# A decoder step with a mixture of experts: other buffers and another order for past values and input columns, and two experts scattered in one product

**Trace summary.** One profiled execution on the slowest core, in us unless ns is written; L12 is line 12 of the kernel. 1 busy time (PEld: TensorE's weight loads), 2 busy tenths in 40 slices (PEclk: granted clock), 3 DMA queues, 4 the chain that ended last, 5 costly groups with the idle time before them and its releaser, 6 DMA issues.

```text
span 1311.2 us, 16129 instructions
## 1 busy us (share of the span) xinstructions
PE 1256.5 (96%) x6658; PEld 532.0 (41%) x6658; DVE 409.3 (31%) x661; ACT 220.4 (17%) x464; POOL 26.5 (2%) x45
## 2 busy tenths in 40 slices
PE   6998988999999999999999999999999999999997
PEld 3467753455553333333333333333333333333332
DVE  1237951343442332222322222332222222222223
ACT  2116562224220110001110000110000011100000
POOL 0002310000000000000000000000000000000000
PEclk9989998999889999999999999999999999999999
DMA  9354069653969999999999999999999999999994
GB/s 346 133 181 180 2 234 395 257 200 101 405 234 395 429 427 427 427 427 427 429 427 427 428 428 427 428 427 427 428 427 426 430 427 427 428 427 426 429 427 181
DMA packets 54562, 470.78 MB, mean 359 GB/s; under 512 B 6321, under 2 KB 6577, under 8 KB 27876
## 3 DMA queue, kind: packets, MB, share of 16 engines
q1 hardware_dynamic: 52724, 463.69, 85.5%
q0 software_dynamic: 1776, 6.14, 1.4%
HBM read 463.94 MB, written 5.88 MB: 358 GB/s over the span
## 4 chain that ended last, share of the span: by engine, by line
PE 68%; DMA 19%; DVE 8%; ACT 2%; SPq 1%; issue 1%; DVEq 0%; ACTq 0%
PE PS L1121 25%; PE PS L1192 14%; DMA params<-in_w_gate_up 6%; PE PS L1100 6%; DMA arena<-in_w_gate_up 6%; DMA ring<-in_w_gate_up 6%; PE PS L432 4%; PE PS L461 3%; DVE arena L1853 2%; PE PS L816 2%; PE PS L777 2%; DVE arena L1851 1%; DVE arena L1848 1%; PE PS L1180 1%; ACT arena L2236 1%; PE PS L738 1%
## 5 line engine op out<-in xcount | busy, mean ns | idle before, releaser
L1121 PE MATMUL PS<-ring,arena 128*64 128x512 f32 x1376 | 312.2, 596 | 4.7 <-DMA ring<-in_w_gate_up 4.5
L1833 DVE TENSOR_TENSOR X<-X,PS 128x1024 f32<-128x1024 f32 (+1 forms) x99 | 120.3, 1217 | 538.9 <-PE PS L1100 538.9
L1121 PEld LDWEIGHTS PS<-ring,arena 128*64 128x64 f32 x1376 | 93.6, 136 | 212.6 <-issue 186.3
L1192 PE MATMUL PS<-ring,params 128*64 128x512 f32 x688 | 154.7, 597 | 0.0
L1121 PE MATMUL PS<-arena 128*64 128x512 f32 x496 | 113.3, 596 | 3.3 <-DMA arena<-in_w_gate_up 3.2
L1100 PE MATMUL PS<-arena 64*128 64x512 f32 x396 | 111.2, 640 | 0.9 <-ACT arena L2246 0.9
L2236 ACT ACTIVATE arena<-arena 128x512 f32<-128x512 f32 x32 | 20.1, 629 | 533.6 <-DVE arena L1848 533.6
L1192 PEld LDWEIGHTS PS<-ring,params 128*64 128x64 f32 x688 | 46.5, 137 | 104.3 <-issue 104.3
L1121 PEld LDWEIGHTS PS<-arena 128*64 128x64 f32 x496 | 34.0, 137 | 78.5 <-issue 68.1
L1848 DVE TENSOR_SCALAR arena<-PS 128x512 f32<-128x512 f32 x32 | 22.1, 692 | 134.3 <-PE PS L1121 134.3
L1145 PE MATMUL PS<-arena 128*128 128x256 f32 x256 | 63.8, 392 | 0.0
(11 more groups left out here) (342 smaller groups left out, 1107.7 us busy)
## 6 DMA issues: line engine op xcount, KB each, us to landing
ring<-in_w_gate_up SPq DMA_DIRECT2D x86, 2048.0 KB, 30.5
ring<-in_w_down SPq DMA_DIRECT2D x43, 2048.0 KB, 32.9
arena<-in_w_gate_up SPq DMA_DIRECT2D x31, 2048.0 KB, 32.4
arena<-in_w_down SPq DMA_DIRECT2D x11, 2048.0 KB, 31.2
params<-in_w_gate_up SPq DMA_DIRECT2D x11, 2048.0 KB, 31.3
params<-in_w_down SPq DMA_DIRECT2D x10, 2048.0 KB, 32.6
ring<-in_w_in SPq DMA_DIRECT2D x6, 2048.0 KB, 17.5
ring<-in_cache_win_k SPq DMA_DIRECT2D x4, 2048.0 KB, 8.8
```

The source lines that it names most:

```text
L1121: last = mm(PS[64 * half:64 * half + 64, GU_BANKS[nb], :], XT[i // GROUP][:, k, i % GROUP, :], w[:, k % 2, c:c + 512], start=False, stop=k ...
L1192: last = mm(PS[64 * half:64 * half + 64, DOWN, :], AT[:, k % 4, 64 * (k // 4):64 * (k // 4) + 64], w[:, k % 4, half * 512:(half + 1) * 512 ...
L1833: v.tensor_tensor(x, x, PS[0:n, b:b + 2, :], ALU.add).then_inc(sem("scatter_added"), 1)
```

**Starting point.**

- median of three runs: 1313.47 us
- profiled execution, its own time: 1313.37 us
- its span in the profile: 1311.2 us
- TensorE busy: 1256.5 us (96%)
- VectorE busy: 409.3 us (31%)
- ScalarE busy: 220.4 us (17%)
- HBM read: 463.94 MB, 358 GB/s over the span

**Computes.**

```python
def dilated_attention_sample(q, k, v, k_past, v_past):
    k_all = jnp.concatenate([k_past.astype(jnp.float32), k], axis=1)
    v_all = jnp.concatenate([v_past.astype(jnp.float32), v], axis=1)
    return combine_by_denominator([dilated_gather_sample(q, k_all, v_all, n_buf, w, d) for w, d in DILATIONS])
...
    def expert_block(args):
        xe, e = args
        gu = xe @ w_gate_up[e] + b_gate_up[e]
        g = jnp.minimum(gu[:, 0::2], SWIGLU_LIMIT)
        u = jnp.clip(gu[:, 1::2], -SWIGLU_LIMIT, SWIGLU_LIMIT)
        act = (u + 1.0) * (g * jax.nn.sigmoid(SWIGLU_ALPHA * g))
        return act @ w_down[e] + b_down[e]

    yb = lax.map(expert_block, (xb, block_e))
    out = jnp.zeros((n_tok, d), jnp.float32).at[row_tok].add(yb.reshape(n_rows, d) * row_w[:, None])
```

**Patch.** The loads of X's second tile, the sample rows and the convolution state go behind the first weights, and the transposes of the second tile go into the first product. V0 takes slot 4 before Vold, and K3 goes to slot 2, behind Vold. ScalarE copies eight more turned keys before it takes the root, and calls Exp once ahead of its use. In the experts, SW's two halves belong to two successive experts, YB is 1024 wide, and the scatter is done at even experts only, with 128 instead of 64 partitions; the copy of YB becomes two copies of 64 partitions. The table of what is spread to both halves shrinks to one half.

```diff
-         ("K3", 4, 1, "scores_s_ready", 2), ("V0", 2, 1, "att_rows_ready", 1), ("V1", 3, 1, "att_rows_ready", 1),
-         ("Vold", 0, NB, "att_rows_ready", 2), ("V2", 1, 1, "att_rows_ready", 2), ("V3", 5, 1, "att_rows_ready", 2),
-         ("wout0", 4, 1, "mixed_ready", 5), ("wout1", 2, 1, "mixed_ready", 5), ("wmk", 3, 1, "mkv_ready", 2),
+         ("V0", 4, 1, "att_rows_ready", 1), ("Vold", 0, NB, "att_rows_ready", 2), ("K3", 2, 1, "scores_s_ready", 2),
+         ("V1", 3, 1, "att_rows_ready", 1), ("V2", 1, 1, "att_rows_ready", 2), ("V3", 5, 1, "att_rows_ready", 2),
+         ("wout0", 2, 1, "mixed_ready", 5), ("wout1", 4, 1, "mixed_ready", 5), ("wmk", 3, 1, "mkv_ready", 2),
...
-            transpose_rows(XN, (0, 1), 0)
+            transpose_rows(XN, (0,), 0)
...
                     for k in range(KT):
+                        if g == 0 and t == 0 and k == 6:
+                            transpose_rows(XN, (1,), 0)
                         last = mm(PS[:, 2 * g + t, :], hT[:, k, t * P:(t + 1) * P], w[:, k, :],
...
             def scatter(t, banks):
+                n = ROWS[t]
                 for half in range(2):
-                    r = slice(64 * half, 64 * half + 64)
-                    last = mm(PS[:, banks[half], :], SW[r, t * P:(t + 1) * P], YB[r, :],
+                    last = mm(PS[0:n, banks[half], :], SW[:, COL0[t]:COL0[t] + n], YB[:, half * 512:(half + 1) * 512],
                               start=True, stop=True)
...
                     if k == 1:
                         pe.wait_ge(sem("y_rows_ready"), it + 1)
+                    if k == 1 and e % 2 == 0:
                         pe.wait_ge(sem("sw_ready"), q + 1)
                         pe.wait_ge(sem("scatter_added"), 3 * q + 1)
                         scatter(0, SCATTER)
-                    elif k == 4:
+                    elif k == 4 and e % 2 == 0:
                         pe.wait_ge(sem("scatter_added"), 3 * q + 2)
                         scatter(1, SCATTER)
...
-                for half in range(2):
-                    spread(POST, POS_BANK, half)
+                spread(POST, POS_BANK, e % 2)
...
-                pe.wait_ge(sem("scatter_added"), 3 * q + 3)
-                scatter(2, SCATTER)
+                if e % 2 == 0:
+                    pe.wait_ge(sem("scatter_added"), 3 * q + 3)
+                    scatter(2, SCATTER)
...
             norm_rows(X, 0)
+            keep_columns(0, "norm_mix", (0,))
             norm_rows(X, 1)
-            keep_columns(0, "norm_mix", (0,))
...
-                for t in range(2):
-                    dve.wait_ge(sem("scattered"), 3 * q + t + 1)
-                    add_scattered(t, SCATTER[0])
+                if i % 2 == 0:
+                    for t in range(2):
+                        dve.wait_ge(sem("scattered"), 3 * q + t + 1)
+                        add_scattered(t, SCATTER[0])
...
-            keep_keys(10, 12)
+            keep_keys(10, 20)
             act.wait_ge(sem("y_gated"), 3)
             square_y(2)
             act.wait_ge(sem("y_squared"), 3)
             root(RS, SSQ, 512)
-            keep_keys(12, 22)
+            s.activation(sm(6, 1), cst("eps"), ACT.Exp)
+            keep_keys(20, 22)
...
-                s.copy(YB, PS[:, DOWN, :]).then_inc(sem("y_rows_ready"), 1)
+                for half in range(2):
+                    ins = s.copy(YB[own, half * 512:(half + 1) * 512], PS[64 * half:64 * half + 64, DOWN, :])
+                ins.then_inc(sem("y_rows_ready"), 1)
...
-            sp.dma_start(X[:, 1, :], a["x_prompt"][0, P:SEQ]).then_inc(sem("x_loaded"), 16)
-            sp.dma_start(X[0:NTS, 2, :], a["x_sample"].rearrange("b t d -> (b t) d")).then_inc(sem("x_loaded"), 16)
-            sp.dma_start(SC[0:24], a["state_conv"].rearrange("l b i c -> (l b i) c")).then_inc(sem("state_conv_loaded"), 16)
...
                 if u == 0:
+                    sp.dma_start(X[:, 1, :], a["x_prompt"][0, P:SEQ]).then_inc(sem("x_loaded"), 16)
+                    sp.dma_start(X[0:NTS, 2, :], a["x_sample"].rearrange("b t d -> (b t) d")).then_inc(sem("x_loaded"), 16)
+                    sp.dma_start(SC[0:24], a["state_conv"].rearrange("l b i c -> (l b i) c")
+                                 ).then_inc(sem("state_conv_loaded"), 16)
```

More of the change, by code:

```diff
@@ L55 @@
          ("K1", 3, 1, "scores_s_ready", 1), ("scratch", 4, 0, "y_carried_ready", 2), ("K2", 5, 1, "scores_s_ready", 2),
-         ("K3", 4, 1, "scores_s_ready", 2), ("V0", 2, 1, "att_rows_ready", 1), ("V1", 3, 1, "att_rows_ready", 1),
-         ("Vold", 0, NB, "att_rows_ready", 2), ("V2", 1, 1, "att_rows_ready", 2), ("V3", 5, 1, "att_rows_ready", 2),
-         ("wout0", 4, 1, "mixed_ready", 5), ("wout1", 2, 1, "mixed_ready", 5), ("wmk", 3, 1, "mkv_ready", 2),
+         ("V0", 4, 1, "att_rows_ready", 1), ("Vold", 0, NB, "att_rows_ready", 2), ("K3", 2, 1, "scores_s_ready", 2),
+         ("V1", 3, 1, "att_rows_ready", 1), ("V2", 1, 1, "att_rows_ready", 2), ("V3", 5, 1, "att_rows_ready", 2),
+         ("wout0", 2, 1, "mixed_ready", 5), ("wout1", 4, 1, "mixed_ready", 5), ("wmk", 3, 1, "mkv_ready", 2),
          ("wmv", 0, 1, "mkv_ready", 4), ("wmq", 1, 1, "mq_ready", 3), ("wmo", 5, 1, "mixed_ready", 10),
-         ("mem0", 4, 2, "att_rows_ready", 3), ("mem1", 2, 2, "att_rows_ready", 3),
+         ("mem0", 2, 2, "att_rows_ready", 3), ("mem1", 4, 2, "att_rows_ready", 3),
          ("mem2", 3, 2, "att_rows_ready", 4), ("mem3", 1, 2, "att_rows_ready", 4)]
@@ L310, in build, with gathered_pair @@
         GWT = X[96:128, 2, NTOK:2 * NTOK]
[L311 to L322, removed]
+        YB = ar(9472, D)
+        XT = [[ar(10752 + 256 * k, GROUP, SLOTS) for k in range(6)] + [ar(5120, GROUP, SLOTS), ar(10496, GROUP, SLOTS)],
+              [ar(3072 + 256 * k, GROUP, SLOTS) for k in range(KT)]]
+        def gathered_pair(g, j):
+            if g == 0 and j == 3:
+                return ar(5120, 2, 10496 - 5120)[:, :, 0:256]
+            return ar((10752, 3072)[g] + 512 * j, 2, 256)
+        SEL = ar(12288, 3, GROUP, SLOTS)
+        GW = ar(13060, 3, NE)
+        MSK = ar(13156, 3, NE)
+        LG = ar(13252, 3, NE)
+        OH4 = ar(13348, 3, TOPK, NE)
+        G1 = ar(13060, 2, SLOTS * 4)
+        U1 = ar(13572, 2, SLOTS * 4)
+        SG = ar(14084, 2, SLOTS * 4)
+        AC = ar(13060, 512)
         EROW = pr(WDT0, SLOTS)
@@ L327, in build @@
         AT = pr(SPARE2 + UNIT, 4, P)
-        GWR = pr(SPARE2 + UNIT + 4 * P, NTOK)
-        assert SPARE2 + UNIT >= MIX0 and SPARE2 + UNIT + 4 * P + NTOK <= WDT0
+        SW = pr(SPARE2 + UNIT + 4 * P, NTOK)
+        GWR = pr(SPARE2 + UNIT + 4 * P + NTOK, NTOK)
+        assert SPARE2 + UNIT >= MIX0 + 4 * NTOK and SPARE2 + UNIT + 4 * P + 2 * NTOK <= WDT0
+        PAIRS = NE // 2
         WEIGHTS = [ring[:, 0], ring[:, 4], ring[:, 2], ring[:, 3], ring[:, 1], ar(14724, UNIT), ar(5376, UNIT),
@@ L1120, in expert @@
                         c = half * 1024 + nb * 512
-                        last = mm(PS[64 * half:64 * half + 64, GU_BANKS[nb], :], XT[i // GROUP][:, k, i % GROUP, :],
+                        last = mm(PS[64 * half:64 * half + 64, GU_BANKS[nb], :], XT[i // GROUP][k][:, i % GROUP, :],
                                   w[:, k % 2, c:c + 512],
@@ L1169, in expert @@
                     sample_rows(0, half)
-                for half in range(2):
-                    spread(POST, POS_BANK, half)
+                spread(POST, POS_BANK, e % 2)
                 for half in range(2):
                     sample_rows(1, half)
-                for half in range(2):
-                    last = spread(GWT, GW_BANK, half)
+                last = spread(GWT, GW_BANK, e % 2)
                 last.then_inc(sem("side_done"), 1)
@@ L1203, in _ @@
                 for e in range(NE):
-                    expert(r, e, r * NE + e, r * (NE + 1) + e, r * NE + 4 * (e // GROUP + 1), r * groups + e // GROUP)
+                    expert(r, e, r * NE + e, r * (PAIRS + 1) + e // 2, r * NE + 4 * (e // GROUP + 1), r * groups + e // GROUP)
                 pe.wait_ge(sem("xt_ready"), r * NE + NE + 4)
-                pe.wait_ge(sem("sw_ready"), r * (NE + 1) + NE + 1)
+                pe.wait_ge(sem("sw_ready"), r * (PAIRS + 1) + PAIRS + 1)
                 pe.wait_ge(sem("y_rows_ready"), r * NE + NE + 1)
-                pe.wait_ge(sem("scatter_added"), 3 * (r * (NE + 1) + NE) + 1)
+                pe.wait_ge(sem("scatter_added"), 3 * (r * (PAIRS + 1) + PAIRS) + 1)
                 for t in range(3):
@@ L1821, in _ @@
             dve.wait_ge(sem("sw_cleared"), 1)
-            for half in range(2):
-                v.tensor_copy(SW[64 * half:64 * half + NE, 0:NTOK], PS[0:NE, ROUTE_BANKS[0], 0:NTOK])
+            v.tensor_copy(SW[0:NE, 0:NTOK], PS[0:NE, ROUTE_BANKS[0], 0:NTOK])
             v.tensor_copy(GWT, PS[0:NE, ROUTE_BANKS[0], 0:NTOK])
@@ L1856, in expert @@
                                        ALU.add, ALU.mult).then_inc(sem("act_ready"), 1)
[L1858 to L1863, removed]
+                if i % 2 == 0:
```

(35 more changed lines are left out.)

**After the run.** The kernel now needs 0.58% more time.

The change makes the kernel slower: 1322.41 us median of five runs (1318.10 to 1322.91) against 1313.28 us before. The ratio is 1.0058, with a 95% interval of 1.0045 to 1.0070, so between 5.9 and 9.2 us at 1313.28 us; the medians differ by 9.1 us. The profiled execution took 1322.91 us, with a span of 1320.6 us, 9.4 us longer than before.

What follows compares the result with a forecast made beforehand. The experts were taken to be bound by loads at 427 to 428 GB/s. Start -0.8 us, later V2, V3 and output weights +1.5 us, last work 0 us: sum +0.7 us, forecast 1313.8 us, range 1307 to 1318 us.

Steps and rivals of the forecast that it cites:

- the size of K3's delay and of what follows from it: Before the experts: K3 lands about 199 us; V2, V3 and the output weights are freed some 4 us later: +1.5 us.
- slower case: Store of the states holds the queue longer, K3 comes 8 us later than about 199 us: 1320 us; chance of slower 0.09.
- the experts are bound by their loads: Experts' stage: transfers busy without a gap at 427 to 428 GB/s; TensorE only catches up sooner and then waits.
- scatters in pairs take half the time: Experts' scatter: pairs take away half of 111.2 us of products, about 55 us, and half of VectorE's additions.
- the end: Last expert's work after the stream of loads: one scatter goes and one copy comes, 0 us.
- The early keys and the early Exp: Ahead of the root, key copies take away about 2 us of waiting; early Exp, a part of 2.10 us.
- The new start: Kernel's start: first weights used some 1.8 us earlier than 14.07 us, second tile's transposes cost about 1 us: -0.8 us.

**Why the prediction was wrong.**

**The main cause.** The kernel got slower because the load of the past keys K3 was put behind the load of the past values Vold in the one queue that issues the loads. That queue issues in order and stood 21.6 us at Vold, whose buffer held the states until their store had landed. K3, which before was issued near 163 us, was issued at 193.08 us and came 8.68 us late for TensorE. V2 and V3, the past values whose buffers come free only when the scores that need K3 are done, were issued late in turn, and TensorE waited 5.43 us for them. The new order of loads alone made the kernel before 9.9 us slower (1323.22 us); with the old order put back the changed kernel took 1311.57 us instead of 1322.41 us; with K3 ahead of Vold and nothing else different it took 1312.95 us.

**The step that failed: the size of K3's delay and of what follows from it.** The prediction named the mechanism, K3 behind Vold and Vold behind the store of the states, but let it cost only 1.5 us. Three terms were too small, and one was left out.

K3 was to land at about 199 us; it was used at 203.01 us. The store landed at 187.96 us, 1 us later than assumed, and from there to K3's use 15.05 us passed, not 12. This is that stretch of the kernel after (busy time of each engine, then granted clock, DMA share and GB/s):

```profile
187.96:203.01 15.05, 5.68 (x47) 4.65 (x45) 1.81 (x5) 6.78 (x14) 0.00 (x0) 0.81 0.96 364
```

At 364 GB/s that is 5.5 MB. The prediction counted the 4.2 MB of Vold and K3, in 12 us, which is 350 GB/s; so the rate that it assumed was not too high, but its bytes were too few. Two more loads were on their way in that stretch: rows of the memory, 1 MB issued at 182.09 us, and V1, 2 MB issued right behind K3. How the 1.3 MB divide between them is not shown.

Then the prediction left 4.5 us from K3's landing to the end of its turning; the turning took 5.9 us. The term that was left out is TensorE's clock. After the wait of 8.68 us it was granted 0.50, the lower of its two levels (1.2 GHz), and the same 32 products took 5.93 us that took 4.01 us at a granted clock of 1.00 with K3 ahead of Vold. So the first weighting of values began at 214.46 us, where the prediction had it at 209.6 us "as before".

Last, V2, V3 and the first output weights are issued from 214.53 us on, when the second scores are done; before, that was at 205.85 us. The prediction took 4 us for this shift; it was 8.7 us. After the wait for V2 and V3 the clock was 0.50 again, and the second weighting took 6.48 us instead of 4.50 us. The output projection came 9.18 us late instead of 1.5 us. The prediction's slower case, 1320 us if K3 came 8 us later than 199 us, had the same fault: K3 came 4 us later, and the time was 1322.41 us. There is also a slip in the sum: +0.7 us on 1313.47 us is 1314.2 us, not 1313.8 us.

**Right: the experts are bound by their loads.** The stage moves 427 to 428 GB/s before and after, and the experts' part alone (the scatter in pairs and its two copies), put into the kernel before, left the use of the last expert's fourth weights where it was (1286.28 us against 1286.19 us), though TensorE had fewer products to do. In all six kernels 903.3 to 903.9 us lie between the first expert's first product and that point. The Trainium skill says in "Perfetto Trace Analysis", section Roofline, that when only one core is active it can pull more than its share of the memory's bandwidth but is bounded by its 16 DMA engines, at about 435 GB/s; the trace agrees, with 427 to 428 GB/s on the one core that runs here. Because the loads set the pace, whatever delays the first expert's products delays the end: 8.14 us at the first expert, 7.7 us at the last one's fourth weights.

**Wrong, without a price in that stage: that scatters in pairs take half the time.** The prediction took 55 us of products away; the sum fell from 111.2 to 99.5 us. Before, a tile's scatter was four instructions of 64 partitions in 1.13 us; in the change it is four instructions of 128 partitions in 1.98 us (one of each, from the kernel before and the kernel after):

```profile
702.48 1.13 PE L1100 MATMUL PS<-arena 64*128 64x512 f32 x4
```

```profile
731.41 1.98 PE L1111 MATMUL PS<-arena,params 128*128 128x512 f32 x4
```

Once for two experts that is 1.98 us instead of 2.26 us. By these times the two halves, which lie on different partitions, had already shared the array. The Trainium skill says in "TensorEngine Tiling (Array Packing)", section Key Properties, that different tiles can execute their weight loads and products in parallel; the trace agrees, 1.13 us for four instructions that take 1.98 us when each uses all 128 partitions.

**Wrong by 1.7 us: the end.** The prediction set one scatter less against one copy more and came to 0 us. The three last scatters went from 2.85 to 5.53 us, and the last copy, now two of 64 partitions, from 0.58 to 1.17 us; less waiting for the additions behind them and one scatter less, 1.7 us remain. The kernel before with the experts' part alone took 1316.02 us, 1.6 to 4.1 us more (ratio 1.0012 to 1.0031).

**The early keys and the early Exp: as expected, by the trace.** Eight more turned keys copied ahead of the root were to save about 2 us of waiting, and Exp called once early a part of a wait of 2.10 us. With the old order of loads put back into the changed kernel the first scores began 2.3 us earlier and the output projection 3.4 us earlier than before. No run has these two steps alone.

**The new start: no gain.** With three loads moved behind the first weights, these were to be used 1.8 us earlier, with 0.8 us left over after the transposes that now stand between the products. They were used 0.3 us earlier in the changed kernel (13.77 us against 14.07 us), and 1.4 and 1.8 us earlier in the two kernels with the same start, the one with the old order put back and the one with K3 ahead of Vold. But by the next long run of input products the changed kernel was 1.7 us behind (25.83 us against 24.10 us), the other two at 24.21 and 23.74 us. In the changed kernel the transposes put 0.7 us between the first sixteen products, and these products took 10.3 us instead of 8.9 us. Why they were slower these runs do not show: the granted clock is 1.00 in both.

**What to carry to other kernels.**

Where one queue issues all loads in order, a load whose buffer is not yet free holds up every load behind it, here for 21.6 us. Before such a list is changed, write beside each load when its buffer comes free and when it is first needed, and put no load that is needed soon behind one whose buffer is free late; follow the delay on to the buffers that the delayed work frees, and price the work after a long wait from rows at the lower clock. And before two products are merged to save time, look whether they already run beside each other in the array.

**What the runs showed that was not expected.**

- After waits of 8.68, 5.43 and 3.89 us TensorE's granted clock was 0.50, and work that takes 4.01, 4.50 and 4.50 us at 1.00 took 5.93, 6.48 and 7.44 us. Taking the wait of 3.89 us away saved 6.8 us of TensorE's time at that place.
- Four f32 scatter instructions of 64 partitions took 1.13 us; four of 128 partitions with the same 512 columns took 1.98 us. Merging two half-height products into one of full height saved 12%, not half.
- An ACT copy of 64 partitions by 512 took as long as one of 128 by 512: two copies in 1.17 us, one in 0.58 us.
- The same first load, issued at the same place, was used at 13.77, 12.63 and 12.24 us in three kernels with the same start (the changed one, and those with the old order put back and with K3 ahead of Vold). Why it varies these runs do not show.
